# Re-placing VectorE and ScalarE steps between the projection tiles of a hybrid decoder layer, and loading x in four parts

## The chip, the cores and the metric

One core of a Trainium2 chip runs the whole layer in one launch. The metric is the device time in microseconds (us), the median of several runs. Engines are called TensorE (PE in the profile), VectorE (DVE), ScalarE (ACT), GpSimd (POOL) and SyncE (SP). PEld is TensorE's loading of weights, which lies beside its matmuls.

## What is computed

One decoder layer on x of 256 tokens by 2048 features in float32. Normalised x is projected on ten groups of columns; three mixers work on them (a gated linear recurrence "HGRN2", a complex diagonal state space "S5", a stick-breaking attention); their outputs are gated, merged and projected; a gated MLP with a short causal convolution follows.

```python
h = rms_norm(x, norm_mix_g)
q, f, i, g, u, sq, sk, sv, gates = split(h @ w_in)      # 8 groups of 512 columns, 3 x 2048 of gates
o_a = hgrn2_mixer(q, f, i, g, ...)
o_b = s5_mixer(u, ...)                                  # x_t = Abar x_{t-1} + Bbar u_t, y = Re(C x) + D u, GLU
o_c = stick_breaking_mixer(sq, sk, sv, ...)
merged = sum_k sigmoid(gate_k) * (o_k @ w_branch[k])
x = x + merged @ w_out
x = x + (silu(up[..., :D_FF]) * up[..., D_FF:]) @ w_down   # up = conv(rms_norm(x) @ w_up), width 3
```

## The kernel before

**Tiles and pieces.** Every projection goes through TensorE as tiles of 128 output columns. A tile of the input projection takes 16 blocks of 128 features, in two *pieces* of 8 blocks (512 KB of weights each). Each float32 weight is split in two parts: ScalarE copies `raw` to `w_hi` with rounding (`hi`, L689) and VectorE subtracts to get `w_lo` (`lo`, L999). TensorE then does three products of 256 columns per block (w_hi with both parts of the activations, w_lo with the high part), 48 matmuls per tile, and waits for `lo_ready` ahead of each piece. The ring of pieces has four places, so piece p+4 can be loaded only when piece p is split, and `hi` of p+4 waits until TensorE has used p. SyncE issues the loads of the pieces.

**Input stage.** `IN_TILES` = 80 tiles: eight on x without the norm (`a_raw`, tiles 0 to 7), eight more on it with a scale afterwards (to `NORM_T` = 16), then 64 on the normalised `a_in`. Between the tiles lie the mixers' steps, in an order written out by hand: each engine has a function `mixers(n)` with `if n == ...` steps. TensorE runs `mixers(n)` behind tile n. ScalarE and VectorE run `mixers(n + 1)` in turn n, behind the splits of the pieces 2n+4 and 2n+5 (which belong to tile n+2); in turn n up to 15 VectorE also scales tile n, and from 16 on ScalarE empties tile n's bank (`out_tile`, with a sigmoid from tile 32 on). The table `AT` gives the tiles of TensorE's small products. All engines work strictly in this order, so a long step delays the splits behind it.

**The steps that matter here.**
- `lev0` to `lev8`, at tiles 12, 14, ... 28: products of the recurrence. The factors are two products on VectorE (L1202, L1203) after two exponentials on ScalarE (L757, L758); a VectorE copy follows at the odd tiles (L1218, L1220).
- The second split: x times rstd is split into `a_in[:, k, 0]` (ScalarE, L831) and `a_in[:, k, 1]` (VectorE, L1232), four of the 16 k at each of the tiles 11 to 14; tile 16 is the first that reads it.
- `s5_input_weights(r)`: two full and two half-height products on VectorE (recorded as L1023), at tiles 16 and 17; the product `s5_bT` (eight transposes, L407) reads them at tile 18 and ScalarE copies them out a tile later (L735).
- `sb_vT`: eight transposes at tile 36, copied out by ScalarE at 37 (L789), behind `rough_root("k")` (two functions, with a table load each). `z0` and `z1` follow at tile 39; they need the normalised q and k, and `z1` the pair of banks that `sb_vT` used.
- The angle tables of S5, four groups: on VectorE a product and a rounding, then a difference and four multiply-adds, then a rounding and a difference, at three tiles in a row from `TABLE_AT[g]` (20, 24, 28, 55), and three functions on ScalarE at the next. The states of S5 are worked at the tiles `STATES_AT[k]` + 1, 2, 3 on VectorE (`STATES_AT` is 43, 46, 51, 54, 59, 62, 67, 70), so that the last table lies beside the state steps of 55, 56 and 57.

**Branch stage** (behind the input stage and the GLU). 16 groups of three tiles, one per branch (36 matmuls in all), each multiplied by its gate on VectorE (L1415, into a ring of six); GpSimd adds the three (`merge`: L1580, L1582), ScalarE and VectorE split the sum (L894, L1406). VectorE does the `lo` of the weights two groups ahead between the gate products of a group, so that a late weight piece holds up gate products, and with them TensorE's four banks. Ahead of the first `merge` GpSimd issues the reload of x for the residual, 2 MB in one DMA on its own queue (L1570), which VectorE waits for in the output stage:

```python
pool.dma_start(x1[:, :, :], xT).then_inc(S("x1_landed"), 16)      # L1570
...
pool.wait_ge(tile_summed, i * (3 * RING) + (BR_T + 3 * j + 3))    # all three gate products
pool.tensor_tensor(m, gated[:, (3 * j) % 6, :], gated[:, (3 * j + 1) % 6, :], ALU.add)
```

The output projection (16 tiles), the up projection (88) and the down projection (16, of 44 blocks) follow.

Of the kernel before, what the change touches and what calls it, by code (L numbers as in the profile page):

```python
# [52 lines left out]
KT = D_MODEL // P  # L53
# [11 lines left out]
RING = 4  # L65
# [14 lines left out]
BR_T = GLU_T + GLU_TILES  # L80
# [8 lines left out]
assert all(x % RING == 0 for x in (GLU_P, BR_P, OUT_P, UP_P, DOWN_P, GLU_T, BR_T, OUT_T, UP_T, DOWN_T))  # L89


AT = {"norm1": 7, "s5_bT": 18, "hg_vT": 15, "hg_o": 30, "hg_ss": 31, "q_ss": 35, "k_ss": 35, "sb_vT": 36,
      "z0": 39, "z1": 39, "within0": 42, "within1": 42, "sb_o": 45}
AT.update({f"lev{k}": 12 + 2 * k for k in range(LEVELS + 1)})
STATES_AT = (43, 46, 51, 54, 59, 62, 67, 70)
AT.update({f"bu{k}": STATES_AT[k - k % 2] for k in range(8)})
AT.update({f"s5_y{c}": STATES_AT[2 * c + 1] + 4 for c in range(4)})
KINDS = (["norm1", "s5_bT"] + [f"lev{k}" for k in range(LEVELS + 1)] + ["hg_vT", "hg_o", "hg_ss", "q_ss", "k_ss", "sb_vT"]
         + ["z0", "within0", "z1", "within1", "sb_o"] + [f"bu{k}" for k in range(8)] + [f"s5_y{c}" for c in range(4)])
PRODUCTS = sorted(KINDS, key=lambda name: (AT[name], KINDS.index(name))) + ["norm2"]  # L100
M = {name: m for m, name in enumerate(PRODUCTS)}

TABLE_AT = [20, 24, 28, 55]

# [8 lines left out]

HEAD_STEPS = [(5, 6, 7), (8,), (9,), (10, 11)]
WARM = 13

MAGIC = 12582912.0
LN2 = math.log(2.0)  # L120
# [7 lines left out]
def layer(nc, xT, w_in, w_glu, w_br, w_out, w_up, w_down, norm_mix, norm_ffn, hg_gain, s5_small, s5_b, s5_c,  # L128
          s5_skip, sb_gain, conv, out):
    ctx = ExitStack()  # L130
    with ctx:
# [28 lines left out]
        x1 = sb("x1", [P, KT, SEQ], F32, late)  # L160
# [17 lines left out]
        s5_bT = sb("s5_bT", [P, 2, CT, P], F32, early)  # L178
# [28 lines left out]
        T = [tmp[:, i, :] for i in range(7)]  # L207
# [13 lines left out]
        def S(name):  # L221
            if name not in sems:
                sems[name] = ctx.enter_context(nc.semaphore(name))
            return sems[name]
# [3 lines left out]
        half_copied, tile_summed = S("half_copied"), S("tile_summed")  # L228
# [453 lines left out]
        def _(act_e):  # L682
# [18 lines left out]
            def rough_root(name, y, v):  # L701

                act_e.wait_ge(S(name + "_var"), 1)
                run(name + "_root", y, v, ACT.Ln)
                run(name + "_root", y, y, ACT.Exp, scale=-0.5)
# [13 lines left out]
            def mixers(n):  # L719
# [63 lines left out]
                    run("k_sq", T[1], flat(SK), ACT.Square)  # L783
                if n == AT["q_ss"] + 1:
                    rough_root("q", T[3], T[2])
                if n == AT["sb_vT"] + 1:
                    rough_root("k", T[6], T[5])
                    wait_product(act_e, "sb_vT")
                    taken(act_e.activation(flat(HG_QQ), product("sb_vT")[:, :], ACT.Copy), "sb_vT")  # L789
                if n == AT["z0"] + 1:  # L790
# [13 lines left out]
                    wait_product(act_e, "sb_o")  # L804
                    taken(act_e.activation(flat(HG_II), product("sb_o")[:, :], ACT.Copy), "sb_o")
                for g in range(4):
                    if n == TABLE_AT[g] + 3:
                        act_e.wait_ge(S("s5_phase"), 9 * (g + 1))
                        cos, sin = s5_tables(g)
                        run("s5_table", flat(sin), flat(cos), ACT.Sin, scale=6.283185)  # L810
                        run("s5_table", flat(cos), flat(cos), ACT.Abs)
                        run("s5_table", flat(cos), flat(cos), ACT.Sin, scale=-6.283185, bias=half_pi[:, 0:1])
# [10 lines left out]
                if n == AT["sb_o"] + 3:  # L823
# [1 line left out]
                    wait_taken(act_e, "sb_o")  # L825
                    run("o_hi", o_hg[:, :, 0, :], HG_GG, ACT.Copy)
                    run("o_hi", o_sb[:, :, 0, :], HG_II, ACT.Copy)
                if 11 <= n < 15:
                    for k in range(4 * (n - 11), 4 * (n - 10)):
                        act_e.wait_ge(S("x_normed"), n - 10)  # L830
                        act_e.activation(a_in[:, k, 0, :], x_first[:, k, :], ACT.Copy, scale=gain_mix[:, k:k + 1]).then_inc(S("a_in_hi"), 1)  # L831

            act_e.dma_start(gain_mix[:, :], norm_mix).then_inc(S("gains_landed"), 16)
# [159 lines left out]
        def _(ve):  # L993
# [119 lines left out]
            def s5_input_weights(r):  # L1113

                c = "s5_setup"
                ve.wait_ge(S("s5_b_landed"), 16)
                b = s5_b_in.rearrange("p r (s c) -> p r s c", c=S5_CH)
                full = [P, ST, S5_CH]
                zr, zi = (bc(s5v(x).unsqueeze(2), full) for x in ("zr", "zi"))
                out_ = s5_bb.rearrange("p (r s g c) -> p r s g c", r=2, s=ST, g=2)  # L1120
                tt(c, b[:, 2], b[:, r], zr, ALU.mult)
                tt(c, b[:, 3], b[:, 1 - r], zi, ALU.mult)
                ve.wait_ge(S("s5_zero"), 2)
                for g in range(2):
                    rows = slice(64 * g, 64 * g + 64)
                    tt("s5_bb", out_[rows, r, :, g, :], b[rows, 2], b[rows, 3], ALU.add if r else ALU.subtract)
# [22 lines left out]
            def mixers(n):  # L1149
# [27 lines left out]
                    s5_angle()  # L1177
                if n == 15:
                    s5_input_gain()
                if n == 16 or n == 17:  # L1180
                    s5_input_weights(n - 16)
                if n == AT["norm1"] + 1:
                    mean("norm1", var[:, :], SEQ)
                    ve.nop().then_inc(S("norm1_var"), 1)
# [26 lines left out]
                for k in range(LEVELS + 1):  # L1211
                    if n == AT[f"lev{k}"] + 1:
# [13 lines left out]
                        wait_taken(ve, f"lev{k}")  # L1226
                        if k < LEVELS - 1:
                            ve.nop().then_inc(S("hg_levels"), 1)
                if 11 <= n < 15:
                    for k in range(4 * (n - 11), 4 * (n - 10)):  # L1230
                        ve.wait_ge(S("a_in_hi"), k + 1)
                        ve.scalar_tensor_tensor(a_in[:, k, 1, :], x_first[:, k, :], gain_mix[:, k:k + 1], a_in[:, k, 0, :].bitcast(F32),  # L1232
                                                ALU.mult, ALU.subtract).then_inc(S("a_in_lo"), 1)
# [85 lines left out]
                        ve.nop().then_inc(S("s5_y"), 1)  # L1319
                for g in range(4):  # L1320
                    cos, sin = s5_tables(g)
                    if n == TABLE_AT[g]:

                        if g == 0:
                            ve.wait_ge(piece_used, 2 * NORM_T)
                        tt("s5_phase", cos, bc(time_f[:, :].unsqueeze(1), [P, 4, SEQ]),
                           bc(s5v("turns")[:, 4 * g:4 * g + 4].unsqueeze(2), [P, 4, SEQ]), ALU.mult)
                        ts("s5_phase", flat(sin), flat(cos), MAGIC, MAGIC, ALU.add, ALU.subtract)
                    if n == TABLE_AT[g] + 1:
                        tt("s5_phase", flat(cos), flat(cos), flat(sin), ALU.subtract)  # L1330
                        for i in range(4):
                            s_ = 4 * g + i
                            issue(ve.scalar_tensor_tensor(cos[:, i, :], time_f[:, :], s5v("turns_lo")[:, s_:s_ + 1], cos[:, i, :],
                                                          ALU.mult, ALU.add), "s5_phase")
                    if n == TABLE_AT[g] + 2:
                        settle(ve, "s5_phase")
                        ts("s5_phase", flat(sin), flat(cos), MAGIC, MAGIC, ALU.add, ALU.subtract)
                        tt("s5_phase", flat(cos), flat(cos), flat(sin), ALU.subtract)
# [106 lines left out]
            def outs(i, last):  # L1445
                for j in range(BANKS):
                    for c in range(2):
                        if last and j >= 2:
                            lo(0, RING, UP_P + 2 * (j - 2) + c)
                        else:  # L1450
                            lo(i, 2 * BANKS, OUT_P + 2 * (j + 2) + c)
                    t = i * BANKS + j
                    add_halves(i * BANKS + (OUT_T + j), j, convd[:, j, :])
                    ve.wait_ge(tile_summed, i * BANKS + (OUT_T + j + 1))
                    ve.wait_ge(S("x1_landed"), 16)
                    ve.tensor_tensor(x1[:, t, :], x1[:, t, :], convd[:, j, :], ALU.add).then_inc(S("x1_ready"), 1)
                    ve.wait_ge(S("h2_hi"), i * BANKS + (j + 1))
                    ve.scalar_tensor_tensor(h2[:, t, 1, :], x1[:, t, :], gain_ffn[:, bass.ds(t, 1)], h2[:, t, 0, :].bitcast(F32),
                                            ALU.mult, ALU.subtract).then_inc(S("h2_lo"), 1)
# [80 lines left out]
        def _(pool):  # L1540
# [26 lines left out]

            pool.wait_ge(S("o_split"), 2)
            pool.wait_ge(S("o_s5_lo"), CT)
            pool.dma_start(x1[:, :, :], xT).then_inc(S("x1_landed"), 16)  # L1570


            def merge(i):
                for j in range(RING):
                    u = i * RING + j
                    if not (isinstance(i, int) and i == 0 and j < 2):
                        pool.wait_ge(S("merged_lo"), i * RING + (j - 1))
                    m = merged[:, j % 2, :]
                    pool.wait_ge(tile_summed, i * (3 * RING) + (BR_T + 3 * j + 3))
                    pool.tensor_tensor(m, gated[:, (3 * j) % 6, :], gated[:, (3 * j + 1) % 6, :], ALU.add).then_inc(S("merged2"), 1)  # L1580
                    pool.wait_ge(S("merged2"), u + 1)
                    pool.tensor_tensor(m, m, gated[:, (3 * j + 2) % 6, :], ALU.add).then_inc(S("merged"), 1)  # L1582

            merge(0)
# [98 lines left out]
```

## Time and profile before

| | us |
|---|---|
| median of 3 runs | 1419.68 (1418.05 to 1420.31) |
| the profiled execution | 1416.86 |
| its span, first to last instruction | 1415.2 |
| TensorE busy, matmuls | 1401.0 |
| VectorE busy | 1036.5 |
| ScalarE busy | 764.4 |
| GpSimd busy | 136.7 |

The input stage ends near 510 us, the branch stage lies from 521 to about 590, output, up and down projection fill the rest. A matmul's end is modelled in the records, so that "idle" ahead of a matmul is about 0.1 us shorter than the true gap. The clock that the throttle granted to TensorE is 0.998 of full speed on the mean.

### The profile page before, as it was taken

How to read it: one execution, taken by the hardware profiler on the slowest of the kernel's cores; microseconds unless marked ns; L12 is line 12 of the kernel's file. 1: busy time of each engine (PE TensorE's matmuls, PEld its weight loads, DVE VectorE, ACT ScalarE, POOL GpSimd, SP SyncE). 2: the span in 40 equal slices, each digit the busy share in tenths (PEclk: the TensorE clock that was granted, in tenths of full speed). 3: DMA queues.
4: the chain of work that ended last, by engine and by line, in shares of the span. 5: the costliest groups of instructions: out<-in, count | busy, mean ns of one | idle time of the engine just before them, and what ended most of it. 6: DMA issues, size and time to landing. Idle time of an engine off the chain costs nothing.

```text
span 1415.2 us, 27392 instructions
## 1 busy us (share of the span) xinstructions
PE 1401.0 (99%) x9654; PEld 1291.2 (91%) x9654; DVE 1036.5 (73%) x1412; ACT 764.4 (54%) x1058; POOL 136.7 (10%) x182
## 2 busy tenths in 40 slices
PE   9999999999999999999999999999999999999999
PEld 8999999899999999988888888888888888888888
DVE  7898867688997767777687777777777776445443
ACT  7674778844544454454655555555555554334342
POOL 1200000000000003322111111111111110000000
PEclk9999999999999999999999999999999999999999
DMA  8655544455455556666566656666566665666663
GB/s 291 184 171 165 164 149 153 145 179 178 147 182 177 184 190 217 204 190 192 164 208 194 192 179 194 191 191 190 182 191 192 184 193 182 204 196 193 196 205 112
DMA packets 75503, 261.66 MB, mean 185 GB/s; under 512 B 8688, under 2 KB 9232, under 8 KB 75312
## 3 DMA queue, kind: packets, MB, share of 16 engines
q1 hardware_dynamic: 74304, 256.41, 57.3%
q0 software_dynamic: 992, 4.37, 1.0%
q8 instruction: 44, 0.72, 0.2%
q14 instruction: 19, 0.16, 0.0%
q10 hardware_dynamic: 144, 0.01, 0.0%
HBM read 258.66 MB, written 2.10 MB: 184 GB/s over the span
## 4 chain that ended last, share of the span: by engine, by line
PE 84%; DVE 8%; issue 3%; ACT 2%; POOL 1%; DMA 1%; SPq 0%; POOLq 0%; DVEq 0%; ACTq 0%
PE bank L342 38%; PE bank L356 22%; PE bank L344 20%; DVE w_lo L999 3%; PE pair L401 2%; PE bank L367 1%; POOL merged L1580 1%; ACT w_hi L689 1%; DMA raw<-w_br 1%; POOL merged L1582 1%; DVE tmp L1023 0%; DVE a_in L1232 0%; ACT gates L699 0%; DVE proj L1023 0%; DMA x_first<-xT 0%
## 5 line engine op out<-in xcount | busy, mean ns | idle before, releaser
L999 DVE TENSOR_TENSOR w_lo<-raw,w_hi 128x1024 fp32r<-128x1024 f32 x496 | 584.7, 1191 | 311.3 <-ACT w_hi L689 307.3
L689 ACT ACTIVATE w_hi<-raw 128x1024 fp32r<-128x1024 f32 x496 | 507.8, 1030 | 413.1 <-PE bank L344 200.7
L342 PE MATMUL bank<-h,w_hi 128*128 128x512 f32 x1408 | 488.4, 390 | 0.0
L344 PE MATMUL bank<-h,w_lo 128*128 128x256 f32 x1408 | 397.1, 282 | 0.0
L356 PE MATMUL bank<-a_in,w_hi 128*128 128x256 f32 x2048 | 367.3, 283 | 5.2 <-DVE w_lo L999 5.2
L356 PEld LDWEIGHTS bank<-a_in,w_hi 128*128 128x128 f32 x2048 | 314.1, 189 | 9.9 <-issue 6.9
L342 PEld LDWEIGHTS bank<-h,w_hi 128*128 128x128 f32 x1408 | 264.2, 188 | 55.4
L356 PE MATMUL bank<-a_in,w_lo 128*128 128x256 f32 x1024 | 286.7, 280 | 0.0
L344 PEld LDWEIGHTS bank<-h,w_lo 128*128 128x128 f32 x1408 | 266.1, 189 | 0.0
L342 PE MATMUL bank<-act,w_hi 128*128 128x512 f32 x660 | 228.8, 390 | 0.0
L356 PEld LDWEIGHTS bank<-a_in,w_lo 128*128 128x128 f32 x1024 | 194.1, 190 | 0.0
L344 PE MATMUL bank<-act,w_lo 128*128 128x256 f32 x660 | 186.1, 282 | 0.0
L342 PEld LDWEIGHTS bank<-act,w_hi 128*128 128x128 f32 x660 | 123.8, 188 | 26.0
L344 PEld LDWEIGHTS bank<-act,w_lo 128*128 128x128 f32 x660 | 124.7, 189 | 0.0
L1607 POOL TENSOR_TENSOR padded<-sum_u,rstd 128x256 f32<-128x256 f32 x88 | 73.7, 838 | 413.3 <-DVE sum_u L1020 400.5
L342 PE MATMUL bank<-a_in,w_hi 128*128 128x512 f32 x256 | 89.0, 390 | 0.5 <-DVE a_in L1406 0.5
L344 PE MATMUL bank<-a_in,w_lo 128*128 128x256 f32 x256 | 72.2, 282 | 0.0
L939 ACT ACTIVATE silu<-convd 128x256 f32<-128x256 f32 x43 | 18.0, 418 | 96.0 <-DVE convd L1472 96.0
L1470 DVE SCALAR_TENSOR_TENSOR convd<-padded,taps,convd 128x256 f32<-128x256 f32 x88 | 62.7, 712 | 1.0 <-ACT convd L959 1.0
L1472 DVE SCALAR_TENSOR_TENSOR convd<-padded,taps,convd 128x256 f32<-128x256 f32 x88 | 53.9, 613 | 11.5
L342 PEld LDWEIGHTS bank<-a_in,w_hi 128*128 128x128 f32 x256 | 48.0, 188 | 10.8 <-DVE a_in L1406 0.8
L696 ACT ACTIVATE half<-bank 128x256 f32<-128x256 f32 x135 | 49.2, 364 | 3.9 <-PE bank L344 3.9
(209 smaller groups left out, 1384.3 us busy)
## 6 DMA issues: line engine op xcount, KB each, us to landing
raw<-w_up SPq DMA_DIRECT2D x176, 512.0 KB, 3.7
raw<-w_in SPq DMA_DIRECT2D x156, 512.0 KB, 4.3
raw<-w_down SPq DMA_DIRECT2D x80, 512.0 KB, 4.2
raw<-w_out SPq DMA_DIRECT2D x32, 512.0 KB, 4.1
raw<-w_br SPq DMA_DIRECT2D x16, 512.0 KB, 3.5
raw<-w_br SPq DMA_DIRECT2D x16, 256.0 KB, 3.3
raw<-w_down SPq DMA_DIRECT2D x16, 256.0 KB, 2.7
x_first<-xT SPq DMA_DIRECT2D x8, 256.0 KB, 5.4
```

Source lines behind the costliest of these rows:

```text
L342: pe.matmul(bank[b][:, :], w[:, k * P:(k + 1) * P], a.rearrange("p a t -> p (a t)"), start=first and n == 0, stop=False, skip_group_check= ...
L344: mm = pe.matmul(bank[b][:, 0:SEQ], l[:, k * P:(k + 1) * P], a[:, 0, :], start=False, stop=last and n == len(blocks) - 1, skip_group_check ...
L356: mm = pe.matmul(bank[n % BANKS][:, 0:SEQ], x[:, k * P:(k + 1) * P], src[:, PIECE * h + k, part, :], start=h == 0 and k == 0 and m == 0, s ...
L367: mm = pe.matmul(bank[b][:, 0:SEQ], x[:, k * P:(k + 1) * P], rhs(k, part), start=first and k == 0 and m == 0, stop=last and k == blocks - ...
L401: mm = pe.matmul(out_[p0:p1, c0:c1], lhsT, rhs, start=start, stop=stop, skip_group_check=True)
L689: act_e.activation(w_hi[s][:, 0:blocks * P], raw[s][:, 0:blocks * P], ACT.Copy).then_inc(hi_ready, 1)
L696: act_e.activation(half[j % 2][:, :], bank[j % BANKS][:, SEQ:2 * SEQ], ACT.Copy).then_inc(half_copied, 1)
L939: act_e.activation(silu[:, :], convd[:, (j - 3) % 4, :], ACT.Silu).then_inc(S("silu_done"), 1)
L999: ve.tensor_tensor(w_lo[s][:, w], raw[s][:, w], w_hi[s][:, w].bitcast(F32), ALU.subtract).then_inc(lo_ready, 1)
L1470: ve.scalar_tensor_tensor(c, padded[:, j % 2, 1:SEQ + 1], taps[:, t, 1:2], c, ALU.mult, ALU.add).then_inc(S("tap1"), 1)
L1472: ve.scalar_tensor_tensor(c, padded[:, j % 2, 0:SEQ], taps[:, t, 0:1], c, ALU.mult, ALU.add).then_inc(S("conv_done"), 1)
L1607: pool.tensor_tensor(padded[:, j, 2:], sum_u[:, j, :], rstd[:, :], ALU.mult).then_inc(S("up_scaled"), 1)
```

## The change

Five edits. The second split takes three k at each of the tiles 11 to 14 and four at tile 15. `s5_input_weights` go to the tiles 17 and 19 and `s5_bT` to 20 (`lev3` and `s5_bT` thereby swap places in the row of products that share two pairs of banks). `sb_vT` goes to 38, while `rough_root("k")` stays at 37. The last angle table goes to 50, 51, 58, and 59 for ScalarE. x is reloaded in four parts of 512 KB, each issued at the head of a `merge` of four groups, the later ones behind a wait for the part before; and the first addition of a merge waits for two gate products in place of three.

```diff
-AT = {"norm1": 7, "s5_bT": 18, "hg_vT": 15, "hg_o": 30, "hg_ss": 31, "q_ss": 35, "k_ss": 35, "sb_vT": 36,
+AT = {"norm1": 7, "s5_bT": 20, "hg_vT": 15, "hg_o": 30, "hg_ss": 31, "q_ss": 35, "k_ss": 35, "sb_vT": 38,
-TABLE_AT = [20, 24, 28, 55]
+TABLE_AT = [(20, 21, 22, 23), (24, 25, 26, 27), (28, 29, 30, 31), (50, 51, 58, 59)]
+def split_chunks(n):
+    return range(3 * (n - 11), KT if n == 15 else 3 * (n - 10))
...
+                if n == AT["k_ss"] + 2:
+                    rough_root("k", T[6], T[5])
                 if n == AT["sb_vT"] + 1:
-                    rough_root("k", T[6], T[5])
                     wait_product(act_e, "sb_vT")
...
-                    if n == TABLE_AT[g] + 3:
+                    if n == TABLE_AT[g][3]:
...
-                if 11 <= n < 15:
-                    for k in range(4 * (n - 11), 4 * (n - 10)):
-                        act_e.wait_ge(S("x_normed"), n - 10)
+                if 11 <= n < 16:
+                    for k in split_chunks(n):
+                        act_e.wait_ge(S("x_normed"), k // 4 + 1)
...
-                if n == 16 or n == 17:
-                    s5_input_weights(n - 16)
+                if n == 17 or n == 19:
+                    s5_input_weights((n - 17) // 2)
...
-                    ve.wait_ge(S("x1_landed"), 16)
+                    ve.wait_ge(S("x1_landed"), i * 16 + 16)
...
-            pool.dma_start(x1[:, :, :], xT).then_inc(S("x1_landed"), 16)
             def merge(i):
+                if not isinstance(i, int):
+                    pool.wait_ge(S("x1_landed"), i * 16)
+                tiles = slice(i * RING, (i + 1) * RING) if isinstance(i, int) else bass.ds(i * RING, RING)
+                pool.dma_start(x1[:, tiles, :], xT[:, tiles, :]).then_inc(S("x1_landed"), 16)
                 for j in range(RING):
...
-                    pool.wait_ge(tile_summed, i * (3 * RING) + (BR_T + 3 * j + 3))
+                    pool.wait_ge(tile_summed, i * (3 * RING) + (BR_T + 3 * j + 2))
                     pool.tensor_tensor(m, gated[:, (3 * j) % 6, :], gated[:, (3 * j + 1) % 6, :], ALU.add).then_inc(S("merged2"), 1)
                     pool.wait_ge(S("merged2"), u + 1)
+                    pool.wait_ge(tile_summed, i * (3 * RING) + (BR_T + 3 * j + 3))
```

VectorE's loop over the second split and its three table steps change in the same way as ScalarE's.

## Rows read from the trace of the kernel before

**Rows 1.** The page, part 1: busy time of each engine.
```profile
PE 1401.0 (99%) x9654; PEld 1291.2 (91%) x9654; DVE 1036.5 (73%) x1412; ACT 764.4 (54%) x1058; POOL 136.7 (10%) x182
```
**Rows 2.** Busy time and granted clock by stretch; the first line names the columns.
```profile
core 0: us, PE busy (x) PEld busy (x) DVE busy (x) ACT busy (x) POOL busy (x), PEclk, DMA share, GB/s
107.00:111.00 4.00, 2.09 (x41) 1.82 (x40) 3.83 (x8) 1.33 (x2) 0.00 (x0) 1.00 0.60 224
255.80:259.20 3.40, 3.40 (x19) 3.40 (x18) 3.33 (x4) 2.73 (x5) 0.00 (x0) 0.50 0.71 258
378.70:382.10 3.40, 3.40 (x18) 3.40 (x18) 3.32 (x5) 0.31 (x1) 0.00 (x0) 0.50 0.71 202
```
**Rows 3.** Timeline of TensorE: start, us, what, in brackets the idle before it.
```profile
94.15 1.15 PE L401 MATMUL pair<-tmp 128*64 128x64 f32 x32 [0.91 <-DVE tmp L1203]
109.55 1.15 PE L401 MATMUL pair<-tmp 128*64 128x64 f32 x32 [1.91 <-DVE tmp L1203]
255.21 0.48 PE L356 MATMUL bank<-a_in,w_hi 128*128 128x256 f32 x2 [3.08 <-DVE w_lo L999]
378.44 0.57 PE L356 MATMUL bank<-a_in,w_hi 128*128 128x256 f32 x2 [2.15 <-DVE w_lo L999]
538.29 0.47 PE L382 MATMUL bank<-o_s,w_hi 128*128 128x256 f32 x2 [1.45 <-DVE gated L1415]
596.03 0.50 PE L342 MATMUL bank<-a_in,w_hi 128*128 128x512 f32 x1 [0.48 <-DVE a_in L1406]
```
**Rows 4.** Timeline of VectorE, tiles 14 to 20.
```profile
95.46 1.67 DVE L1232 SCALAR_TENSOR_TENSOR a_in<-x_first,gain_mix,a_in 128x256 fp32r<-128x256 f32 x4
106.39 0.87 DVE L1023 TENSOR_TENSOR proj<-proj,s_t 128x256 f32<-128x256 f32 x2
...
128.38 1.23 DVE L999 TENSOR_TENSOR w_lo<-raw,w_hi 128x1024 fp32r<-128x1024 f32 x1 [2.99 <-ACT w_hi L689]
```
**Rows 5.** Chain of waits (first line); ScalarE's, VectorE's timeline, tiles 37 to 39.
```profile
208.59 22.40 PE bank L356 x192
...
251.76 1.02 ACT L789 ACTIVATE proj<-pair 128x1024 f32<-128x1024 f32 x1
252.69 1.99 ACT L689 ACTIVATE w_hi<-raw 128x1024 fp32r<-128x1024 f32 x2
...
259.89 1.28 DVE L1030 SCALAR_TENSOR_TENSOR proj<-proj,gain_sb,tmp 128x1024 f32<-128x1024 f32 x1
```
**Rows 6.** Timeline of VectorE, turns 51 to 56.
```profile
339.48 1.23 DVE L999 TENSOR_TENSOR w_lo<-raw,w_hi 128x1024 fp32r<-128x1024 f32 x1 [2.39 <-ACT w_hi L689]
...
365.57 1.22 DVE L1023 TENSOR_TENSOR tmp<-time_f,s_t 128x1024 f32<-128x1024 f32 x1
366.82 0.69 DVE L1026 TENSOR_SCALAR tmp<-tmp 128x1024 f32<-128x1024 f32 x1
...
375.49 1.67 DVE L1333 SCALAR_TENSOR_TENSOR tmp<-time_f,s_t,tmp 128x256 f32<-128x256 f32 x4
377.08 2.35 DVE L999 TENSOR_TENSOR w_lo<-raw,w_hi 128x1024 fp32r<-128x1024 f32 x2
```
**Rows 7.** DMA issues, last column us to landing: 524:536 (first two), then 536:560.
```profile
x<-xT POOLq DMA_DIRECT2D x1, 2048.0 KB, 8.7
raw<-w_br SPq DMA_DIRECT2D x2, 512.0 KB, 7.4
...
raw<-w_br SPq DMA_DIRECT2D x6, 512.0 KB, 3.6
```
**Rows 8.** ScalarE's, GpSimd's timeline, branch stage; then the stores' issue (ns, min/median/max).
```profile
546.97 1.06 ACT L689 ACTIVATE w_hi<-raw 128x1024 fp32r<-128x1024 f32 x1 [1.86 <-PE bank L382]
...
546.65 0.86 POOL L1580 TENSOR_TENSOR merged<-gated 128x256 f32<-128x256 f32 x1 [2.43 <-DVE gated L1415]
...
592.53 1.65 POOL L1580 TENSOR_TENSOR merged<-gated 128x256 f32<-128x256 f32 x1 [1.82 <-DVE gated L1415]
...
L1615 POOL DMA_DIRECT2D out<-x x3: 531/538/582, 1233.4 to 1355.4; - x3
```

More of the change, by code:

```diff
@@ L1228, in mixers @@
                             ve.nop().then_inc(S("hg_levels"), 1)
-                if 11 <= n < 15:
-                    for k in range(4 * (n - 11), 4 * (n - 10)):
+                if 11 <= n < 16:
+                    for k in split_chunks(n):
                         ve.wait_ge(S("a_in_hi"), k + 1)
@@ L1321, in mixers @@
                     cos, sin = s5_tables(g)
-                    if n == TABLE_AT[g]:
+                    if n == TABLE_AT[g][0]:
                         if g == 0:
@@ L1328, in mixers @@
                         ts("s5_phase", flat(sin), flat(cos), MAGIC, MAGIC, ALU.add, ALU.subtract)
-                    if n == TABLE_AT[g] + 1:
+                    if n == TABLE_AT[g][1]:
                         tt("s5_phase", flat(cos), flat(cos), flat(sin), ALU.subtract)
@@ L1334, in mixers @@
                                                           ALU.mult, ALU.add), "s5_phase")
-                    if n == TABLE_AT[g] + 2:
+                    if n == TABLE_AT[g][2]:
                         settle(ve, "s5_phase")
```

## The prediction, made before the changed kernel had run

> **What bounds the kernel now.** I read the page first: TensorE is busy for 1401.0 of 1415.2 us [rows 1], so the whole change can work on little more than 14 us. Where those lie is read from TensorE's timeline, by the idle time in brackets. Six stalls matter, and the reader is to see in each row how long it is and who ended it [rows 3]: 0.91 us ahead of `lev1` and 1.91 ahead of `lev2` (VectorE's second factor), 3.08 ahead of tile 39 and 2.15 ahead of tile 58 (`lo` of a weight piece), 1.45 in the branch stage (a gate product that had not freed its bank), 0.48 in the first output tile (the last merged block). They make 9.98. Two cost more than their idle time: behind those of 3.08 and 2.15 us the granted clock is 0.50, its lower level of 1.2 GHz, for a stretch of 3.4 us each, while the stretch around the stall of 1.91 us shows 1.00, the level of 2.4 GHz [rows 2]. At half speed 3.4 us do the work of 1.7, so each fall costs 1.7 more. In all 9.98 + 3.4 = 13.4 us can be had. For each stall I then went back along the engine named in the bracket, to find what made it late.
>
> **Second split and S5 weights (`lev1`, `lev2`).** Four of VectorE's split products take 1.67 us, 0.42 each [rows 4]. Up to `lev1` the change does nine of them in place of twelve, 1.25 us less on an engine that the timeline shows without a gap there, so the factors come 1.25 earlier: the stall of 0.91 goes, with 0.3 to spare. At `lev2` this gain isn't added to the next one: by then all sixteen are done in both kernels. There only the input weights count: four products in two rows of 0.87 us each (the first is shown [rows 4]; the other, for the two half-height products, is like it), with the links between them 1.8 us, which lie ahead of `lev2`'s factors before and behind them after. `lev2` thus starts 1.8 us earlier, and TensorE, which arrives 0.91 earlier, still waits about 1.0. Gain by here: **1.8 us**, not 2.8. Bounds: 1.25 if ScalarE's high parts hold VectorE up, 2.8 if both stalls go.
> The weights at 17 take the place of the weights that stood there. Those at 19 are 1.8 us more on VectorE; it then stands idle for 2.99 us before the next piece [rows 4], so they are hidden; without that cover they would cost 1.8 at `lev4`. `s5_bT`'s transposes now stand between tile 20 and `lev4`, which gives `lev4`'s factors more time and takes the same from `lev3`'s.
>
> **`sb_vT` at 38 (tile 39).** The stall of 3.08 ends with the `lo` of tile 39's first piece; ahead of its `hi` ScalarE works off the functions for k and then the copy of `sb_vT`, at 251.76, and `hi` starts at 252.69 [rows 5]. Without the copy there `hi` starts 0.93 earlier. The transposes move behind tile 38, so TensorE's own work up to tile 39 is the same, and the stall is 3.08 - 0.93 = 2.15, or **0.93** gained. The copy, now behind the next pieces' splits, has the whole of tile 39 for itself before `z1` needs its banks. Does the clock still fall? The trace shows it falling behind an idle time of 2.15 us and not behind 1.91 [rows 2, 3]: this one lies on the border. I take it as not falling, since the transposes right ahead of the wait leave TensorE busy for up to 0.9 us of what was idle when measured from the end of tile 38. That returns 1.7, but not all of it: tile 39 takes 48 matmuls of 22.40/192 = 0.117 us, 5.6 us [rows 5], so it would end near 254.3 + 5.6 = 259.9, while k's normalisation ends at 259.89 + 1.28 - 0.93 = 260.2 on VectorE [rows 5], which `z0` needs; with the way of the semaphore 0.4 us are waited. **0.93 + 1.7 - 0.4 = 2.2** without the fall, 0.93 with it.
>
> **The last table (tile 58).** In turns 54 and 55 (the steps of 55 and 56) VectorE's state steps and table steps stand one behind the other without a gap until the `lo` at 377.08 [rows 6], for which TensorE waits. The table's share ahead of it is 1.22 + 0.69, then a difference like the first product (1.22) and 1.67: 4.8 us [rows 6]. Without it that `lo` comes up to 4.8 us earlier than now and the stall needs 2.15: it goes, 2.6 us to spare, and with it the fall of the clock, 1.7. Gain **3.85**. What becomes late next: at 50 and 51 the same 4.8 us come in, where VectorE stood idle for 2.39 us before one piece [rows 6]; what is left over, 2.4 us or less, meets splits that work a whole tile, 5.6 us, ahead of TensorE (turn 51 splits the pieces of tile 53). At 58 VectorE has the two `lo` (2.35 [rows 6]) and the table's last 1.9, 4.3 of 5.6 us. ScalarE's three functions and their table load go one tile on, from 58 to 59; behind them in its queue stand the `hi` of the pieces for tile 61, over a tile ahead of their use. I put all this at nothing; if that cover fails, 3.85 comes back (below).
>
> **x in four parts (branch stage).** GpSimd's load of 2 MB takes 8.7 us to land, and weight pieces issued while it runs take 7.4 in place of 3.6 [rows 7]. VectorE does their `lo` between the gate products, the banks stay full, and TensorE stands for 1.45. A part of 512 KB is a quarter: some 8.7/4 = 2.2 us. Before ScalarE takes such a piece it waits 1.86 us for TensorE to free the ring, not for the landing [rows 8], and the banks cover some more; so a piece that is 2.2 late in place of 3.8 costs nothing on TensorE. The stall goes, **1.45** (bounds 0 and 1.45). The three later parts fall into the same stage, 144 matmuls or 17 us from one another, and are hidden by the same margin; each would cost at most what the big one costs now. GpSimd's queue: a further issue of 0.54 each (as those of the stores, L1615), with the merge's additions behind it, in its idle time of 2.43 us per group [rows 8].
> The Trainium skill, page "DMA: Bandwidth & Descriptors", section "Queues, rings and completion order", says that each DMA engine goes round between the queues that have work, packet by packet. By that rule the first weight piece behind the reload would meet as many bytes of x in either kernel, and the edit would win nothing there. The landing of 7.4 against 3.6 us does not decide it: it shows that a piece gets much less than its turn in bytes, or stands behind x altogether.
>
> **First addition earlier.** At the end of the stage the first addition starts with the third gate product, takes 1.65 us and holds up the last block [rows 8]; TensorE waits 0.48 for it [rows 3]. The second and third product come right behind one another there, so the start moves by only about 0.4: **0.4**. Bounds 0 and 0.48.
>
> **The sum.** 1.8 + 2.2 + 3.85 + 1.45 + 0.4 = 9.7 us. The profiled execution took 1416.86, 2.8 less than the median of the runs shown; the sum is a difference between two executions, so I take it from the median: 1419.7 - 9.7 = **1410.0**. By the profiled execution it would be 1407.2.
>
> **Rivals.**
> 1. The clock still falls behind tile 39's shorter stall. For it: 2.15 us of idle time had it fall at tile 58 [rows 2, 3]. 1.7 - 0.4 = 1.3 less gain: 1411.3.
> 2. Round-robin, by the row on x as a mechanism of this kernel: a part of x goes ahead of the first piece as before, the 1.45 stay: 1410.0 + 1.45 = 1411.5. Against it: 7.4 us for a piece, almost the 8.7 of x itself [rows 7].
> 3. The table's stall comes back, at 52 or at 60: steps 51 and 59 are not empty (a tail of the state output), and ScalarE has three functions and two table loads in turn 58. Then 3.85 are not won: 1413.9. Against it: the idle time of VectorE [rows 6].
> 4. Nothing that can be measured: the chain on VectorE closes up again at both places, at `lev2` and at the table, and the clock falls twice as now. Left are 0.93 + 1.45 + 0.4 = 2.8: 1416.9, within 0.2%, about what a measurement of this kernel can tell from no change.
> 5. Slower: the parts' issue inside GpSimd's loop, with its address in a register. Three such issues stand ahead of four merges each; behind them wait ScalarE's and VectorE's split of the merged blocks and, over the ring of gates, the banks. GpSimd has 2.43 us idle per group [rows 8], the ring gives another group (36 matmuls, 4.2 us): from 6.6 us per issue on it costs, and to eat the 9.7 and 2.8 more it takes 6.6 + 12.5/3 = 10.8 us each. At 11.5 us it would be 1419.7 - 9.7 + 3 x 4.9 = 1424.7. Against it: the stores, issued in a loop too, take 0.54 us [rows 8].
>
> **Chances.** Forecast 0.44, rival 1 0.24, rival 2 0.09, rival 3 0.13, rival 4 0.07, rival 5 0.03. Faster by over 0.2% (2.84 us) are the first four, 0.90; within it the fifth, 0.07; slower 0.03. Range: the low end is the forecast with both `lev` stalls gone (1.0) and the offset of the profiled execution half kept (1.4), 1407.6; the high end takes in rival 3, 1414. That leaves out under 2 in 10.
>
> **What would show it.** In TensorE's timeline: no idle ahead of `lev1`, about 1 us ahead of `lev2`; about 2 us ahead of tile 39, the granted clock of the stretch behind it 1.00; nothing ahead of tile 58 and a clock of 1.00 there; no wait on a gate product in the branch stage, weight pieces landing in under 6 us beside each part of x; none or 0.1 in the first output tile. On VectorE: the weights' products ahead of the idle time in turn 18, the table's first half in turns 49 and 50. I am wrong if a new idle time stands ahead of a tile between 52 and 62, ahead of `lev4`, or in the branch groups 4, 8 or 12, where the later parts are issued.

## The result and the profile after

| us | before | changed |
|---|---|---|
| median | 1418.87 (4 runs, 1417.13 to 1420.31) | 1407.53 (4 runs, 1407.23 to 1407.67) |
| the profiled execution | 1416.86 | 1407.23 |
| its span | 1415.2 | 1405.7 |
| mean granted clock of TensorE in it | 0.998 | 1.000 |

The ratio is 0.992 (95% interval 0.9903 to 0.9938). The forecast was 1410.0 in a range from 1407.6 to 1414.0; the median lies 0.07 us below the range. From profiled execution to profiled execution the gain is 9.6 us, near the forecast of 9.7 (in part by luck, as the places below show); from median to median it is 11.3. So two questions are open: whether each step did what the working says, and where the other 1.7 us come from.

TensorE's timeline of the changed kernel at the six places of [rows 3] (lines have moved: L401 is now L406, L342 is L347, L999 is L1005, L1415 is L1421):

```profile
93.96 0.63 PE L406 MATMUL pair<-tmp 128*64 128x64 f32 x14
...
108.53 0.69 PE L406 MATMUL pair<-tmp 128*64 128x64 f32 x16 [1.14 <-DVE tmp L1209]
...
253.17 0.47 PE L361 MATMUL bank<-a_in,w_hi 128*128 128x256 f32 x2 [1.79 <-DVE w_lo L1005]
...
259.24 0.45 PE L406 MATMUL pair<-proj 128*128 128x256 f32 x1 [0.17 <-issue]
...
372.94 0.40 PE L361 MATMUL bank<-a_in,w_hi 128*128 128x256 f32 x2
...
586.95 0.39 PE L347 MATMUL bank<-a_in,w_hi 128*128 128x512 f32 x1
```

No idle stands ahead of `lev1`, 1.14 us ahead of `lev2` (forecast: about 1.0), 1.79 ahead of tile 39 (2.15), a short wait ahead of `z0`, none ahead of tile 58 and none in the first output tile. From the first branch tile to the second output tile no row carries a bracket. The stretches where the clock stood at 0.50 before [rows 2], by busy time and clock:

```profile
253.20:256.60 3.40, 3.40 (x29) 3.40 (x30) 3.33 (x4) 3.39 (x6) 0.00 (x0) 1.00 0.66 210
373.00:376.40 3.40, 3.40 (x31) 3.40 (x31) 3.33 (x5) 1.70 (x3) 0.00 (x0) 1.00 0.68 214
```

Where the moved steps went, on VectorE: the second pair of input weights at 19, with little idle left behind it (2.99 in [rows 4]), and the table's first half at 50 and 51:

```profile
123.59 0.88 DVE L1029 TENSOR_TENSOR proj<-proj,s_t 128x256 f32<-128x256 f32 x2
...
126.39 1.23 DVE L1005 TENSOR_TENSOR w_lo<-raw,w_hi 128x1024 fp32r<-128x1024 f32 x1 [0.23 <-ACT w_hi L694]
...
330.74 1.22 DVE L1029 TENSOR_TENSOR tmp<-time_f,s_t 128x1024 f32<-128x1024 f32 x1
...
335.63 1.23 DVE L1029 TENSOR_TENSOR tmp<-tmp 128x1024 f32<-128x1024 f32 x1 [0.16 <-DVE proj L1321]
```

The DMA issues of 517:529 (last column us to landing); out of them the first weight piece behind the part of x, and below it the first one behind the 2 MB in the kernel before; the packets of GpSimd's queue, then, in the changed kernel (517:529) and before (524:536); the four parts by their line, and the last merge on GpSimd:

```profile
raw<-w_br SPq DMA_DIRECT2D x3, 512.0 KB, 3.6
x<-xT POOLq DMA_DIRECT2D x1, 512.0 KB, 4.1
...
raw<-w_br SPq DMA_DIRECT2D x1, 512.0 KB, 4.4
...
raw<-w_br SPq DMA_DIRECT2D x1, 512.0 KB, 8.5
...
q0 software_dynamic: 144, 0.52, 14.3%
...
q0 software_dynamic: 144, 2.10, 45.9%
...
L1581 POOL DMA_DIRECT2D x<-xT x4: 533/562/570, 518.1 to 568.4; - x4
...
583.00 0.74 POOL L1588 TENSOR_TENSOR merged<-gated 128x256 f32<-128x256 f32 x1 [1.65 <-DVE gated L1421]
583.90 1.52 POOL L1591 TENSOR_TENSOR merged<-merged,gated 128x256 f32<-128x256 f32 x1 [0.16 <-POOL merged L1588]
```

A part lands in 4.1 to 4.5 us. The 3.6 is the median of three pieces, of which only one meets the part: the first piece behind the first, second and third part takes 4.4, 5.2 and 4.9 us, where the first behind the 2 MB took 8.5 (the 7.4 of [rows 7] is the middle of 8.5 and 6.3). The parts' issues inside the loop take 0.57 us at most.

**The steps, place by place.** How far the changed kernel's tile starts lie ahead of those of before, from TensorE's timelines of the two profiled executions (tile 14: 87.48 and 88.27 us, and so on):

| up to | ahead, us | gain of the place | forecast |
|---|---|---|---|
| tile 14 (nothing changed by then) | -0.79 | | |
| tile 17 (`lev1`, `lev2`) | 1.02 | 1.81 | 1.8 |
| tile 40 (tile 39 and its clock; 1.12 at tile 36) | 3.13 | 2.01 | 2.2 |
| tile 59 (tile 58 and its clock; 3.18 at tile 57) | 7.07 | 3.89 | 3.85 |
| first output tile (branch stage; 7.08 at its start) | 8.77 | 1.69 | 1.45 |
| second output tile | 9.53 | 0.76 | 0.4 |

The places make 10.2, against 9.7. The changed execution begins 0.8 behind, though nothing was changed there. ScalarE's timeline, before and changed, shows where:

```profile
7.45 0.91 ACT L841 ACTIVATE a_raw<-x_first,gain_mix 128x256 fp32r<-128x256 f32 x2
...
8.26 0.91 ACT L847 ACTIVATE a_raw<-x_first,gain_mix 128x256 fp32r<-128x256 f32 x2 [0.74 <-DMA x_first<-xT]
```

It is the execution of before that is out of the ordinary: in all 13 other profiles of this case ScalarE waits 0.28 to 1.31 us there for a part of x, and tile 8 starts 0.4 to 1.4 us later than its 52.14. That the profiled executions lie 9.6 apart, nearly the forecast, is thus luck in part: the steps brought 10.2, and an early start of before took 0.8 back. The steps were right nearly one by one; the 1.7 us between the two gains are not in any of them.

### The profile page after: what moved, and what is told of

It reads as the page before. It is cut to its first block, busy times and chain, and to the rows that moved or that the text cites. A ratio compares the mean times of both kernels' runs of the same rounds, so it can differ in the third digit from the quotient of the medians.

```text
span 1405.7 us, 27421 instructions
## 1 busy us (share of the span) xinstructions
PE 1396.7 (99%) x9654; PEld 1286.6 (92%) x9654; DVE 1038.7 (74%) x1412; ACT 764.9 (54%) x1058; POOL 142.3 (10%) x185
## 4 chain that ended last, share of the span: by engine, by line
PE 89%; DVE 6%; ACT 3%; issue 1%; DMA 1%; SPq 0%; DVEq 0%; ACTq 0%
PE bank L347 40%; PE bank L361 21%; PE bank L349 21%; PE bank L387 5%; DVE w_lo L1005 2%; PE pair L406 2%; PE bank L372 1%; ACT w_hi L694 1%; DVE a_in L1238 0%; ACT gates L704 0%; ACT tmp L704 0%; DMA x_first<-xT 0%; ACT L704 0%; DVE tmp L1029 0%; DVE tmp L1036 0%
## 5 line engine op out<-in xcount | busy, mean ns | idle before, releaser
L1005 DVE TENSOR_TENSOR w_lo<-raw,w_hi 128x1024 fp32r<-128x1024 f32 x496 | 584.1, 1189 | 299.0 <-ACT w_hi L694 295.0
L347 PE MATMUL bank<-h,w_hi 128*128 128x512 f32 x1408 | 488.4, 390 | 0.0
L347 PEld LDWEIGHTS bank<-h,w_hi 128*128 128x128 f32 x1408 | 264.4, 188 | 55.4
L347 PE MATMUL bank<-act,w_hi 128*128 128x512 f32 x660 | 228.8, 390 | 0.0
L347 PEld LDWEIGHTS bank<-act,w_hi 128*128 128x128 f32 x660 | 123.9, 188 | 26.0
L347 PE MATMUL bank<-a_in,w_hi 128*128 128x512 f32 x256 | 88.8, 390 | 0.0
L1478 DVE SCALAR_TENSOR_TENSOR convd<-padded,taps,convd 128x256 f32<-128x256 f32 x88 | 53.9, 613 | 11.5
L347 PEld LDWEIGHTS bank<-a_in,w_hi 128*128 128x128 f32 x256 | 48.1, 188 | 10.0
```

Source lines behind the costliest of these rows:

```text
L347: pe.matmul(bank[b][:, :], w[:, k * P:(k + 1) * P], a.rearrange("p a t -> p (a t)"), start=first and n == 0, stop=False, skip_group_check= ...
L1005: ve.tensor_tensor(w_lo[s][:, w], raw[s][:, w], w_hi[s][:, w].bitcast(F32), ALU.subtract).then_inc(lo_ready, 1)
L1478: ve.scalar_tensor_tensor(c, padded[:, j % 2, 0:SEQ], taps[:, t, 0:1], c, ALU.mult, ALU.add).then_inc(S("conv_done"), 1)
```

## The experiments

Two theories stood against each other. **A:** the base was wrong. Before spreads from 1417 to 1420 us because TensorE's granted clock falls behind its stalls in some executions and not in others; the change removes stalls, and with them the falls that the profiled execution of before did not have. **B:** the spread has nothing to do with it, and steps were priced too low.

**Before, for its spread.**

> The kernel before, unchanged, for its spread. Theory A (the base was wrong: the spread of before, 1416.9 to 1420.3 us, comes from TensorE's granted clock, which falls behind the stalls ahead of lev2, tile 39, tile 58 or in the branch stage in some executions and not in others, 1.7 us each): the runs differ by steps of about 1.7 us, and the mean granted clock of a run goes down as its time goes up: 0.998 (two falls) near 1417, 0.996 (three or four) near 1419 to 1420. Theory B (the spread has nothing to do with the change, the steps were priced too low): the clock is the same in all runs, 0.998, whatever their time.

Median 1418.37 (11 runs), beside 33 further runs of the same kernel on that chip with 1417.62. Every run lists its mean granted clock. With the runs of before on two other chips, 74 in all:

| mean clock of the run | runs | median, us |
|---|---|---|
| 0.999 | 15 | 1416.31 |
| 0.998 | 32 | 1417.65 |
| 0.996 | 27 | 1419.10 |

The groups are 1.3 and 1.45 us apart, where 1.7 was expected. Both profiled executions of this kernel, at 0.998, have two stretches of 3.4 us at 0.50 ([rows 2] for the first); 1.7 us lost of 1415 are 0.0012 of the mean, so the groups are taken as one, two and three falls. Theory A's first half holds: the time goes with the clock. It is not the whole spread: within a group the times still lie 1.7 to 2.5 us apart, and the profiled execution of 1416.86 is, with its early start, near the fast end of the runs with two falls. The clocks of the three runs shown before the prediction are not on record; by their times, 1420.31 and 1419.68 had three falls.

What a fall costs can be read from the tile starts of all the profiles. From tile 39 to tile 40 those with a fall there take 9.8 us and those without 8.7; from tile 58 to tile 59 it is 8.3 and 6.8. So a fall costs 1.1 us at the one place, where `z0` waits a little in the executions without a fall, and 1.55 at the other, not 1.7 at each.

**The last table alone.** Only the two `TABLE_AT` hunks of the change.

```diff
-TABLE_AT = [20, 24, 28, 55]
+TABLE_AT = [(20, 21, 22, 23), (24, 25, 26, 27), (28, 29, 30, 31), (50, 51, 58, 59)]
```

> The kernel before with the last angle table alone at 50, 51, 58 and 59. Both theories: in the profile no idle time ahead of tile 58, 3.85 us less up to tile 59. Theory A: the median falls by 3.85 or a little more (4 to 5), and some spread is left. Theory B: the median falls by 5 us or more while the profile moves by 3.85.

Median 1415.30 (11 runs, before 1417.62; ratio 0.9983, 0.9974 to 0.9992): 2.3 less, under both theories' figure. In the profile nothing stands ahead of tile 58 and up to tile 59 it won 3.9 (from -0.62 at tile 57 to 3.27 us ahead). But eight of its runs are at 0.998 and three at 0.999: 1.7 falls a run, where before has 2.1 on this chip. So in many runs only the idle time of 2.2 us was won. Theory A had counted a fall behind this stall in every run, and its figure fails by that.

**Split and S5 weights alone.**

```diff
-AT = {"norm1": 7, "s5_bT": 18, ...
+AT = {"norm1": 7, "s5_bT": 20, ...
-                if 11 <= n < 15:
-                    for k in range(4 * (n - 11), 4 * (n - 10)):
+                if 11 <= n < 16:
+                    for k in split_chunks(n):
-                if n == 16 or n == 17:
-                    s5_input_weights(n - 16)
+                if n == 17 or n == 19:
+                    s5_input_weights((n - 17) // 2)
```

> The kernel before with the second split over five tiles, the S5 weights at 17 and 19 and their transposes at 20, nothing else. By the working of the prediction: 1.8 us less, no idle ahead of lev1, about 1.0 ahead of lev2. Theory A: a little more in the median (2 to 3), if the clock also falls ahead of tile 17 in some runs of before. Theory B: 1.8 in profile and median.

Median 1415.24 (11 runs; ratio 0.9979, 0.9970 to 0.9988): 2.4 less, as theory A had it, and 1.81 up to tile 17 in the profile. Six runs at 0.998 (median 1415.94), one at 0.999, four at 1.0 (median 1413.78). The profiled execution is one without a fall, although both late stalls stand in it as before. TensorE's timeline and the busy time behind each:

```profile
254.44 0.47 PE L360 MATMUL bank<-a_in,w_hi 128*128 128x256 f32 x2 [3.08 <-DVE w_lo L1003]
376.54 0.47 PE L360 MATMUL bank<-a_in,w_hi 128*128 128x256 f32 x2 [2.16 <-DVE w_lo L1003]
...
254.40:257.80 3.40, 3.36 (x29) 3.39 (x30) 3.37 (x3) 3.37 (x5) 0.00 (x0) 1.00 0.67 187
376.50:379.90 3.40, 3.36 (x29) 3.39 (x30) 3.33 (x5) 0.61 (x1) 0.00 (x0) 1.00 0.56 190
```

The same idle time of 3.08 us is followed by a clock of 1.00 here and of 0.50 in [rows 2, 3]. A fall is thus no fixed price of a stall.

**`sb_vT` alone.**

```diff
-      ... "sb_vT": 36,
+      ... "sb_vT": 38,
+                if n == AT["k_ss"] + 2:
+                    rough_root("k", T[6], T[5])
                 if n == AT["sb_vT"] + 1:
-                    rough_root("k", T[6], T[5])
```

> The kernel before with sb_vT alone at 38. By the working: 2.2 us less where the clock stays at full speed behind tile 39's shorter stall, 0.93 where it falls. Theory A: runs of both kinds, 1.3 to 1.7 us apart. Theory B: one kind alone.

Median 1416.06 (11 runs; ratio 0.9990, 0.9981 to 0.9999), 1.6 less, in four groups of clock from 1.0 (1413.9) to 0.996 (1418.4). Its profile shows where a further fall can stand. TensorE ahead of `lev2` and of tile 39, then the clock behind `lev2`'s stall and behind tile 58's:

```profile
109.97 1.71 PE L401 MATMUL pair<-tmp 128*64 128x64 f32 x32 [1.97 <-DVE tmp L1204]
256.23 0.47 PE L356 MATMUL bank<-a_in,w_hi 128*128 128x256 f32 x2 [1.79 <-DVE w_lo L1000]
...
110.20:113.60 3.40, 3.40 (x41) 3.28 (x38) 3.33 (x5) 0.00 (x0) 0.00 (x0) 0.52 0.06 23
378.40:381.80 3.40, 3.37 (x29) 3.40 (x30) 3.33 (x5) 0.59 (x1) 0.00 (x0) 1.00 0.67 205
```

Behind `lev2`'s 1.97 us the clock fell this time, and not behind tile 58's stall of 2.16, the other way round than in [rows 2]. So there are three stalls that can bring a fall, and the third is one that the forecast had counted as free of it.

**One stall put back into the changed kernel.**

```diff
-TABLE_AT = [..., (50, 51, 58, 59)]
+TABLE_AT = [..., (55, 56, 57, 58)]
```

> The changed kernel with the last angle table put back to 55, 56, 57 and 58. Theory A (part of the gain is the spread of before, which the change removes with the stalls): the stall of 2.2 us ahead of tile 58 comes back, and with it a spread: runs with a mean granted clock of 1.0 near 1409.8 and runs with 0.999 near 1411.3, while the changed kernel itself shows 1.0 in all its runs. Theory B (the clock has no part in the spread): one kind of run, all within 0.5 us.

Median 1411.45 (5 runs, 1411.19 to 1411.57), 3.9 more than the changed kernel's 1407.53, which comes from another set of runs; the tile starts of the two profiled executions agree, with 3.9 lost between tile 57 and tile 59. The stall is back and the clock falls behind it (timeline and clock):

```profile
375.59 0.47 PE L361 MATMUL bank<-a_in,w_hi 128*128 128x256 f32 x2 [2.16 <-DVE w_lo L1005]
...
376.20:379.50 3.30, 3.30 (x18) 3.30 (x18) 3.20 (x6) 0.00 (x0) 0.00 (x0) 0.50 0.79 253
```

The falls came as A says, the two kinds of run did not: four runs at 0.999, one at 0.998, none at 1.0, all within 0.4 us, which is the spread that B had named. By the mean clock every run had a fall here; what decides it stays open. The run at 0.998 is only 0.1 us slower than the rest. The mean takes in the end of the span too, where a lower clock costs nothing (the profile of the four parts alone, below, shows 0.50 from 1413.6 us on, behind its last matmul, and a mean of 0.997 with two falls), so that a count of falls from the mean can be one too high.

> The changed kernel with sb_vT put back to 36. The stall ahead of tile 39 is again 3.1 to 3.2 us. Theory A: 0.6 us more in runs at clock 1.0 (0.93 less the 0.35 that z0 waits in the changed kernel), 2.0 to 2.2 more in runs at 0.999; the longer stall should show more runs of the second kind than the table's 2.2 us. Theory B: one kind of run.

`sb_vT` put back to 36 in the changed kernel (the hunk above, reversed): median 1409.56 (5 runs). Four runs are at 0.999, median 1409.81, 2.3 more than 1407.53 (forecast 2.0 to 2.2); one is at 1.0 with 1409.08, 1.5 more where 0.6 was forecast, and no faster than the fastest at 0.999 (1409.11). One run is too little to weigh that. The longer stall did not bring more falls than tile 58's: four runs of five against five of five.

**Four parts alone, early addition alone.** Each is its hunk of the change in GpSimd's part, as the diff ahead of the prediction has it; with the parts goes VectorE's wait on `i * 16 + 16`.

> The kernel before with x in four parts alone, the first addition still behind three gate products. By the working: no stall on a gate product in the branch stage, 1.45 to 1.6 us less, weight pieces beside a part landing in under 6 us. By the round-robin rival: the stall stays, no gain. By the rival of the issue inside GpSimd's loop: issues longer than 0.6 us and a later end of the stage.

Median 1415.66 (10 runs, before 1418.13; ratio 0.9982, 0.9973 to 0.9992). The branch stage took 67.20 us where before took 68.89 in its first profile: 1.69 less, without a single bracket on TensorE from 520 to 600 us but that of the first output tile. In the four other profiles with x in one load and three products the stage took 69.0 to 69.4, so the gain is 1.7 to 2.2. The round-robin rival and that of GpSimd's loop fall.

> The kernel before with the first addition behind two gate products alone, x still in one load. By the working: 0.4 us less at the first output tile, the stall of 1.5 beside the load of x stays. If the branch stage's gain beyond the forecast (2.45 us from the start of the stage to the second output tile, where 1.85 was forecast) comes from this edit, 0.7 to 0.8 us.

Median 1417.05 (10 runs; ratio 0.9989, 0.9980 to 0.9998). The branch stage keeps its stall, the first output tile takes 5.55 us in place of 6.31: 0.76, the second of the two figures. The stage itself took 69.46 us, against 68.89 and 69.30 in the two profiles of before, so with x in one load the edit won 0.2 to 0.5 us in the profile; beside the four parts the whole 0.76 is left (67.20 with and without it).

```profile
538.88 0.47 PE L382 MATMUL bank<-o_s,w_hi 128*128 128x256 f32 x2 [1.52 <-DVE gated L1415]
```

Why it is 0.76 and not 0.4 stands in the rows of the last group, GpSimd's additions and VectorE's `lo`: three of before, then two of the changed kernel:

```profile
589.97 0.74 POOL L1582 TENSOR_TENSOR merged<-merged,gated 128x256 f32<-128x256 f32 x1
590.12 1.66 DVE L999 TENSOR_TENSOR w_lo<-raw,w_hi 128x1024 fp32r<-128x1024 f32 x1 [0.51 <-ACT w_hi L689]
...
592.37 1.21 DVE L999 TENSOR_TENSOR w_lo<-raw,w_hi 128x1024 fp32r<-128x1024 f32 x1
...
580.61 0.74 POOL L1591 TENSOR_TENSOR merged<-merged,gated 128x256 f32<-128x256 f32 x1 [0.16 <-POOL merged L1588]
581.36 1.22 DVE L1005 TENSOR_TENSOR w_lo<-raw,w_hi 128x1024 fp32r<-128x1024 f32 x1 [0.29 <-ACT w_hi L694]
```

In before the addition at 589.97 lies beside the `lo` at 590.12, which takes 1.66 us; in the changed kernel the addition is over when the `lo` begins, and it takes 1.22. The last gate products come 0.44 us earlier by that, measured from the start of the first output tile (1.10 for 1.54), and the wait for two products in place of three gives 0.32. The last merge starts 0.76 earlier (1.60 for 2.36; 1.58 with the early addition alone), and the stall is gone. Its worth by the tile's length, 0.76, is more than its bracket of 0.48.

**The changed kernel again, and three versions of it.**

> The changed kernel, unchanged, beside many runs of before on one chip. Theory A (the part of the gain above the forecast is that before loses two to three falls of the granted clock and the change loses none): mean clock 1.0 in all runs, all within 0.7 us of 1407.5; runs of before fall into groups by their clock, and the gain is about 7.5 us plus 1.4 for each fall: 9 over its runs at 0.999, 10 over those at 0.998, 11.5 over those at 0.996. Theory B: a spread as wide as that of before.

Median 1407.56 (5 runs), before 1418.18 (9 runs); ratio 0.9926 (0.9912 to 0.9939). Three runs at 1.0 (median 1407.29), two at 0.999 (1408.13 and 1408.64). So "none" was too strong, and 1408.64 lies outside the 0.7 us: with the first four runs it is, by the mean clock, two falls in nine runs, where before has 2.2 in each. No profile caught one of them, so which stall they stand behind is not shown. By the medians the gain is 10.5 over before's group at 0.998 (1418.01) and 11.7 over that at 0.996 (1419.30); 10 and 11.5 had been expected.

```diff
-                if n == AT["q_ss"] + 1:
+                if n == AT["q_ss"] + 2:
                     rough_root("q", T[3], T[2])
```

> The changed kernel with ScalarE's rough root of q one tile later (at 37, behind the splits of the next pieces), so that ScalarE does not stand 4.9 us for VectorE ahead of those splits. If the order on ScalarE is what makes tile 39 late: its stall of 1.86 us goes, the waits of 0.28 ahead of tile 38 and 0.34 ahead of z0 too; 2.0 to 2.4 us less, 1405.3. If VectorE's normalisation of q and k is what is late next, z0 waits instead and under 1 us is won.

Median 1406.63 (5 runs, all at 1.0), 0.9 less than the changed kernel on that chip and 0.7 less at equal clock (1407.29); over 2 was expected. Tile 39 still waits 1.43 us. ScalarE's timeline shows why:

```profile
239.66 0.36 ACT L722 ACTIVATE gates<-bank 128x256 f32<-128x256 f32 x1
240.04 1.28 ACT L704 ACT_TABLE_LOAD   x1
...
248.46 1.06 ACT L704 ACTIVATE tmp<-tmp 128x1024 f32<-128x1024 f32 x1
249.56 2.00 ACT L694 ACTIVATE w_hi<-raw 128x1024 fp32r<-128x1024 f32 x2
```

The next splits are out of the way, but the four functions, each behind a table load of 1.28 us, now begin behind the emptying of tile 36 and fill 9.5 us in a row until the `hi` of tile 39's piece. Order alone doesn't make that shorter.

```diff
-                if n == 15:
+                if n == 17:
                     s5_input_gain()
-                if n == 17 or n == 19:
-                    s5_input_weights((n - 17) // 2)
+                if n == 19:
+                    for r in range(2):
+                        s5_input_weights(r)
```

> The changed kernel with the S5 input gain (fifteen small VectorE steps, 3.2 us) at 17 in place of 15 and both input weights at 19. If VectorE's chain ahead of lev2 is all that is late there: the rest of lev2's stall, 1.3 us, goes; 1.2 us less, 1406.3. Rival: 3.6 us of weights at 19 make lev4 or the bT transposes late, and what is won at lev2 is lost at tile 20.

Median 1407.12 (5 runs: three at 1.0 with a median of 1406.33, two at 0.999), 0.4 less in the median and 1.0 less at equal clock (1407.29). The profile has no idle ahead of `lev2`, nor at tile 20, and tile 17 starts 1.2 us earlier against tile 14: what was left of `lev2`'s stall was VectorE's chain alone.

> Both of the last two edits on the changed kernel. They work at tiles 16 and 39, so the gains should add: 3.2 to 3.6 us less than the changed kernel, near 1404, with the granted clock at 1.0 in all runs.

Median 1405.67 (4 runs, 1405.20 to 1406.61, all at 1.0), 1.9 less than the changed kernel on the same chip and the fastest of all; ratio to before 0.9909 (0.9894 to 0.9924). At equal clock the two gains add: 0.66 and 0.96 alone, 1.62 together; 3.2 to 3.6 had been expected.

## Why the prediction was wrong where it was

**The step that failed is the sum's base.** The 9.7 us were worked out on the profiled execution, 1416.86 us with two falls, and then taken from the median of the three runs shown, 1419.68, as if the 2.8 us between the two would be left in the changed kernel. Some 0.8 of them are the early start of that one execution; the changed kernel's runs start late as well, so this part was rightly kept. The other 2.0 are not left: a third fall, 1.45 us by the groups of the 74 runs, which the sum had no term for and the changed kernel has lost with nearly all others, and 0.6 by which the three runs lay high among those of three falls (that they had three is read from their times alone). From the median of the runs with two falls, 1417.65, the forecast's own 9.7 gives 1407.95, inside the range, and the 10.2 that the places made gives 1407.5, the measured time. Three runs were too few to show the groups, but the spread of 2.3 us among them was there to be asked about.

From the profiled execution's own time the sum gives 1407.2, as the prediction says, and that of the changed kernel took 1407.23. So close it is by luck: the steps made 0.5 more than the sum and the early start 0.8 less, and the rest came in small gains between the places.

**The clock as a fixed price** was the assumption behind it. The prediction took a fall as following from a long enough idle time, with a border between 1.91 and 2.15 us, at 1.7 us each. The runs show the same 3.08 with and without a fall, 1.97 with one and 2.16 with and without, and prices of 1.1 and 1.55 us. What the change took away are chances of a fall: the stall at tile 58 is gone, that at `lev2` came down to 1.14 and that at tile 39 to 1.79.

**Second split and weights:** right to 0.01 us (1.81), that the two stalls' gains don't add included. **Tile 39:** from tile 36 to the start of tile 39 the change won 0.92 us, as forecast (0.93). The stall is 1.79 and not 2.15, since TensorE comes to it 0.37 later against tile 36; that is no further gain. `z0`'s wait was found; in all 2.01 for 2.2. **The last table:** 3.89 for 3.85, nothing new late at 52 or 60 (rival 3 is refuted). **Four parts:** 1.69 for 1.45; the row's 1.45 is the idle time of a modelled record, and the starts of the matmuls around it lie 1.73 us apart where 0.12 is usual. **Early addition:** 0.76 for 0.4, the one term of the steps that was mis-sized by much, and beyond its bound of 0.48: the bound took the bracket for the worth of the stall, and the working left out that the additions ahead of the last one moved as well and freed a `lo`.

**The rivals.** The clock did not fall behind tile 39 in the profiled execution (rival 1 holds in two runs of nine at most). Round-robin: the Trainium skill's rule in "DMA: Bandwidth & Descriptors", section "Queues, rings and completion order", goes by packets. The prediction counted it in bytes, by which the first weight piece would have been as late as before; it landed in 4.4 us and not in 8.5. Counted in the profile's packets the trace does not speak against the rule: a load of x takes 144 of them in either kernel, of 14.6 KB on the mean in the 2 MB and of 3.6 KB in a part, so that packet by packet a weight piece meets a quarter of the bytes. Whether the rule's packets are those that the profile counts no run shows. The issue in GpSimd's loop takes 0.57 us where the slower rival needed over 10.

**The range** failed by the same step: its low end, 0.07 us above the median, kept half of the 2.8 us between the profiled execution and the median; with all of it taken off the end is 1406.2.

## What to carry to other kernels

Make the sum from the profiled execution to its own counterpart, and ask what lies between it and the median before taking anything from the median: the part of the spread that goes with the granted clock belongs to the stalls, and a change that removes the stalls removes it as well. An agreement of two single executions is worth no more than their starts: here 0.8 us of it came from one DMA. Two stalls in a row on one engine's chain are worth what is taken out of the chain, not the sum of their idle times. On a kernel whose bounding engine is 99% busy, the idle brackets of that engine's timeline, and the lower clock behind them, are nearly the whole budget, and the rows just ahead of each price it: here to within 0.2 us at three of five places and 0.4 at the others.

## What the runs showed of the hardware that was not expected

- The granted clock of TensorE falls to its lower level, 1.2 GHz, for 3.4 us behind some stalls of 2 to 3 us and not behind others of the same length: by the mean clock before has one fall in 15, two in 32 and three in 27 of 74 runs. In the median a fall is worth 1.3 to 1.45 us; by the tile starts it costs 1.1 at tile 39 and 1.55 at tile 58.
- Behind a load of 2 MB on GpSimd's queue the first weight piece of 512 KB on SyncE's queue lands in 8.5 us; behind loads of 512 KB in 4.4 to 5.2, where 3.6 is usual.
- Of GpSimd's addition of 128x256 and VectorE's `lo` side by side, the one that begins first keeps its length and the other is drawn out: 0.74 us and 1.66 with the addition ahead (589.97), 1.65 and 1.21 with the `lo` ahead (592.37, and 592.53 in [rows 8]).
